# First block of a three-block model: loads, transposes, norm, projection, bias rows and gelu as one stage

### What does this kernel compute?

```python
h = _rms_norm(x, attn_norm[l])                 # x * rsqrt(mean(x*x, -1) + eps) * gain
proj = h @ w_in[l]
q, kc, vc, ks_, vs, kw, vw, gl, uv = jnp.split(proj, SPLITS, axis=-1)
...                                            # head norms of q, k_slc, k_win; compressed keys and values
gates = sigmoid(gl.reshape(B, T, G, R, N_BRANCH))
o_nsa = _nsa(q, k_cmp, v_cmp, k_slc, v_slc, k_win, v_win, gates, rel_bias)
o_sgu = _sgu(uv, sgu_norm[l], sgu_w[l], sgu_b[l])   # begins with gelu(uv)
x = x + jnp.concatenate([o_nsa, o_sgu], axis=-1) @ w_out[l]
```

### What does the change do?

One stage, `begin_stage`, takes the place of seven (loads, flip, norm, projection, bias rows, activation, with the small columns). Loads are issued in another order: identity, ones, `x` in four pieces, the bias tables, the first small rows, the first two weight pieces, then the rest. Bias rows are made ahead of the transposes of `x`. Squares are summed by token (four matmuls with one column of ones for each of eight tiles), so that root and reciprocal have 128 x 4 elements; four scaled identities and a matmul with ones spread the result over the partitions, into bank 6. The first half of the projection's first columns goes by feature tiles, each as it is ready. The projection has five banks instead of eight; ScalarE instead of VectorE stores its results and applies gelu on the way. The eight bias products and three jobs of small transposes stand between the projection's matmuls, on banks 5 and 7. Loops over blocks of columns are unrolled. `Columns` is moved up in the file, otherwise as before; `project`, `bias_stage`, `activation_stage`, `load_stage`, `input_parts` and `load_columns` are removed (not shown).

```diff
--- before.py
+++ after.py
...
+    def bank(self, n):
+        return self.core.bank(n % self.banks)
...
+    def multiply(self, pe, s, rider):
+        c, half = divmod(s, 2)
+        self.units.wait_split(pe, c, half)
+        for m in range(4):
+            n = 4 * c + m
+            if half == 0 and n >= self.banks:
+                pe.wait_ge(self.stored, n - self.banks + 1)
+            for k in range(KD // 2):
+                mm = self.passes(c, half, m, k)
+            if half or m == 3:
+                self.units.used(mm, half)
+            rider.on_tensor(pe, s, m)
...
+    def multiply_first(self, pe, rider, ready):
+        self.units.wait_split(pe, 0, 0)
+        for k in range(KD // 2):
+            ready(pe, k)
+            for m in range(4):
+                mm = self.passes(0, 0, m, k)
+        self.units.used(mm, 0)
+        ready(pe, KD - 1)
+        rider.on_tensor(pe, 0, 3)
...
+class Begin:
+    JOB_BANKS = (5, 7)
...
+        self.slots = [(2 + n // 2, 1 + n % 2 * 2) for n in range(Q_HEADS + len(others[1]))]
...
+    def load_first(self, sp):
+        for dst, src in self.constants[0:2]:
+            sp.dma_start(dst, src).then_inc(self.constants_in, 16)
+        x = self.a["x"][0].rearrange("(t p) d -> p t d", p=P)
+        for t in range(TT):
+            sp.dma_start(self.xt[:, t, :], x[:, t, :]).then_inc(self.x_in, 16)
+        sp.dma_start(self.table[0:REL_BUCKETS, :], self.a["rel_bias"]).then_inc(self.bias_in, 16)
+        sp.dma_start(self.buckets[0:REL_BUCKETS + 1, :], self.a["buckets"]).then_inc(self.bias_in, 16)
+        sp.dma_start(self.back, self.a["reversed"]).then_inc(self.bias_in, 16)
+        for dst, src in self.cols_loads:
+            sp.dma_start(dst, src).then_inc(self.cols_in, 16)
...
+    def load_rest(self, sp):
+        sp.wait_ge(self.rows_stored, 2)
+        sp.dma_start(self.rows_dram, self.rows[0:Q_HEADS, :]).then_inc(self.rows_saved, 16)
+        for dst, src in self.constants[2:] + self.others[0]:
+            sp.dma_start(dst, src).then_inc(self.rest_in, 16)
+        sp.wait_ge(self.rows_saved, 16)
+        for h in range(Q_HEADS):
+            sp.dma_start(self.shifted[:, h, :], bass.AP(self.rows_dram.tensor, h * BIAS_ROW, [[1, P], [1, T]])
+                         ).then_inc(self.shifted_in, 16)
...
+    def turn(self, pe):
+        nc, core = self.core.nc, self.core
+        pe.wait_ge(self.bias_in, 48)
+        pe.wait_ge(self.table_ready, 1)
+        n = REL_BUCKETS + 1
+        for c, (lo, w) in enumerate([(0, T), (T, BIAS_ROW - T)]):
+            nc.tensor.matmul(core.bank(6 + c)[0:Q_HEADS, 0:w], self.table[0:n, :], self.buckets[0:n, lo:lo + w],
+                             start=True, stop=True).then_inc(self.rows_made, 1)
+        pe.wait_ge(self.constants_in, 32)
+        pe.wait_ge(self.x_in, 16 * TT)
+        for k in range(KD):
+            if k >= 6:
+                pe.wait_ge(self.rows_stored, k - 5)
+            for t in range(TT):
+                mm = nc.tensor.transpose(core.bank(k)[:, t * P:(t + 1) * P], self.xt[:, t, k * P:(k + 1) * P], self.ident)
+            mm.then_inc(self.turned, 1)
...
+    def total_up(self, pe):
+        nc, core = self.core.nc, self.core
+        pe.wait_ge(self.squared_act, 2)
+        pe.wait_ge(self.squared_dve, 2)
+        for k in range(KD):
+            pe.wait_ge((self.squared_act, self.squared_dve)[k % 2], k // 2 + 1)
+            for t in range(TT):
+                mm = nc.tensor.matmul(core.bank(t)[:, 0:1], self.sq[:, k, t * P:(t + 1) * P], self.ones[:, 0:1],
+                                      start=(k == 0), stop=(k == KD - 1))
+        mm.then_inc(self.total, 1)
+        pe.wait_ge(self.cols_in, 16 * len(self.cols_loads))
+        self.turn_rows(self.cols_job, core.bank(4)).then_inc(self.cols_turned, 1)
...
+    def spread_out(self, pe):
+        for t in range(TT):
+            pe.wait_ge((self.diag_dve, self.diag_act)[t // 2], t % 2 + 1)
+            mm = self.core.nc.tensor.matmul(self.core.bank(6)[:, t * P:(t + 1) * P], self.ones, self.diag[:, t, :],
+                                            start=True, stop=True)
+        mm.then_inc(self.spread, 1)
...
+    def on_tensor(self, pe, s, m):
+        for n, slot in enumerate(self.slots):
+            if slot == (s, m):
+                if n >= 2:
+                    pe.wait_ge(self.kept, n - 1)
+                if n < Q_HEADS:
+                    if n == 0:
+                        pe.wait_ge(self.shifted_in, 16 * Q_HEADS)
+                    mm = self.core.nc.tensor.matmul(self.job_bank(n), self.back, self.shifted[:, n, :], start=True, stop=True)
+                else:
+                    if n == Q_HEADS:
+                        pe.wait_ge(self.rest_in, 16 * (len(self.constants) - 2 + len(self.others[0])))
+                    mm = self.turn_rows(self.others[1][n - Q_HEADS], self.job_bank(n))
+                mm.then_inc(self.made, 1)
...
+    def keep_even(self, act):
+        nc = self.core.nc
+        for k in range(0, KD, 2):
+            act.wait_ge(self.turned, k + 1)
+            nc.scalar.copy(self.core.x[:, k, :], self.core.bank(k)).then_inc(self.kept_act, 1)
+            nc.scalar.activation(self.sq[:, k, :], self.core.bank(k), ACT.Square).then_inc(self.squared_act, 1)
+        nc.scalar.activation(self.warm, self.ones[:, 0:1], ACT.Sqrt)
...
+    def root(self, act):
+        nc = self.core.nc
+        act.wait_ge(self.mean_ready, 1)
+        nc.scalar.activation(self.stat[:, 1, :], self.stat[:, 0, :], ACT.Sqrt).then_inc(self.root_ready, 1)
+        act.wait_ge(self.inverted, 1)
+        for t in (2, 3):
+            nc.scalar.activation(self.diag[:, t, :], self.ident, ACT.Copy, scale=self.stat[:, 2, t:t + 1]
+                                 ).then_inc(self.diag_act, 1)
...
+    def round(self, act, k):
+        act.wait_ge(self.whole, k + 1)
+        self.core.nc.scalar.activation(self.core.h_hi[:, k, :], self.full[:, k, :], ACT.Copy).then_inc(self.rounded, 1)
...
+    def keep_odd(self, dve):
+        v = self.core.nc.vector
+        for k in range(1, KD, 2):
+            dve.wait_ge(self.turned, k + 1)
+            x = self.core.x[:, k, :]
+            v.tensor_copy(x, self.core.bank(k)).then_inc(self.kept_dve, 1)
+            dve.wait_ge(self.kept_dve, k // 2 + 1)
+            v.tensor_tensor(self.sq[:, k, :], x, x, ALU.mult).then_inc(self.squared_dve, 1)
...
+    def scales(self, dve):
+        v, s = self.core.nc.vector, self.stat
+        dve.wait_ge(self.total, 1)
+        v.tensor_scalar(s[:, 0, :], self.core.psum[:, 0:TT, 0:1].rearrange("p t c -> p (t c)"), 1.0 / D, EPS, ALU.mult, ALU.add
+                        ).then_inc(self.mean_ready, 1)
+        dve.wait_ge(self.cols_turned, 1)
+        sources, dst, scale = self.cols_job
+        v.tensor_copy(dst, self.core.bank(4)[:, 0:dst.shape[1]]).then_inc(self.cols_kept, 1)
+        dve.wait_ge(self.root_ready, 1)
+        v.reciprocal(s[:, 2, :], s[:, 1, :]).then_inc(self.inverted, 1)
+        dve.wait_ge(self.inverted, 1)
+        for t in range(2):
+            v.tensor_scalar(self.diag[:, t, :], self.ident, s[:, 2, t:t + 1], None, ALU.mult).then_inc(self.diag_dve, 1)
...
+    def make(self, dve, k):
+        if k == 0:
+            dve.wait_ge(self.spread, 1)
+            dve.wait_ge(self.cols_kept, 1)
+            dve.wait_ge(self.kept_act, KD // 2)
+        self.core.nc.vector.scalar_tensor_tensor(out=self.full[:, k, :], in0=self.core.x[:, k, :], scalar=self.gain[:, k:k + 1],
+                                                 in1=self.core.bank(6), op0=ALU.mult, op1=ALU.mult).then_inc(self.whole, 1)
...
+    def rest(self, dve, k):
+        dve.wait_ge(self.rounded, k + 1)
+        self.core.nc.vector.tensor_tensor(self.core.h_lo[:, k, :], self.full[:, k, :], self.core.h_hi[:, k, :].bitcast(F32),
+                                          ALU.subtract).then_inc(self.rested, 1)
...
+class FirstColumns(Columns):
...
+        Columns.__init__(self, ring, plan, (None, None, 0), BANKS - RIDER_BANKS, None, sems)
...
+    def store(self, act, c, rider):
+        nc, n, at = self.core.nc, self.width(c), c * BANK
+        for m in range(4):
+            self.units.wait_used(act, 1, 4 * c + m + 1)
+            plain = max(0, min(n, U_COL - at))
+            if plain:
+                ins = nc.scalar.copy(self.pr[:, m, at:at + plain], self.bank(4 * c + m)[:, 0:plain])
+            if plain < n:
+                ins = nc.scalar.activation(self.pr[:, m, at + plain:at + n], self.bank(4 * c + m)[:, plain:n], ACT.Gelu_apprx_tanh)
+            ins.then_inc(self.stored, 1)
...
+def begin_stage(core, weight, pr, gates, **begin):
...
+        @block.sync
+        def _(sp):
+            rider.load_first(sp)
+            for s in range(2):
+                columns.load(sp, s)
+            rider.load_rest(sp)
+            for s in range(2, columns.steps):
+                columns.load(sp, s)
+        @block.tensor
+        def _(pe):
+            rider.turn(pe)
```

(286 more changed lines are left out.)

110 lines of the change are left out of this document (removed).

### What does the profiler show before the change?

How to read it: one execution, slowest core, us unless ns; L and a number is a source line. 1 busy time by engine, 2 the same in 40 slices (tenths; PEclk the granted TensorE clock), 3 DMA queues, 4 the chain that set the end, 5 groups by cost and what they waited for, 6 DMA issues and landing times. The chain is left out here.

```text
span 3439.8 us, 40721 instructions
## 1 busy us (share of the span) xinstructions
PE 3154.7 (92%) x15574; PEld 2629.1 (76%) x15574; DVE 1788.7 (52%) x2623; ACT 1241.3 (36%) x1702; POOL 258.0 (8%) x237
## 2 busy tenths in 40 slices
PE   5848899999988999999879999999899989799997
PEld 4627788788877888888777888878777889688886
DVE  3255476735885533357865333385446364453333
ACT  2124443324355322234463222356344534232221
POOL 0001000000400000004000000001000172000000
PEclk8968999999999999999999999999999989899998
DMA  3210232222212332222123332233133301323321
GB/s 107 65 61 13 74 98 98 86 94 79 86 27 74 98 93 94 94 92 82 37 60 100 98 97 87 85 117 105 63 121 141 126 29 50 122 86 98 98 98 49
DMA packets 182273, 290.76 MB, mean 85 GB/s; under 512 B 12093, under 2 KB 113040, under 8 KB 181609
## 3 DMA queue, kind: packets, MB, share of 16 engines
q1 hardware_dynamic: 182121, 288.71, 25.8%
HBM read 268.61 MB, written 10.60 MB: 81 GB/s over the span
## 5 line engine op out<-in xcount | busy, mean ns | idle before, releaser
L624 DVE TENSOR_TENSOR w_lo<-ring,w_hi 128x2048 fp32r<-128x2048 f32 (+1 forms) x209 | 477.6, 2285 | 585.7 <-ACT w_hi L618 585.4
L343 PE MATMUL psum<-h_hi,w_hi 128*128 128x512 f32 x1824 | 716.8, 393 | 2.4 <-SPq L126 1.5
L345 PE MATMUL psum<-h_hi,w_lo 128*128 128x512 f32 x1824 | 710.0, 389 | 0.0
L344 PE MATMUL psum<-h_lo,w_hi 128*128 128x512 f32 x1824 | 709.9, 389 | 0.0
L618 ACT ACTIVATE w_hi<-ring 128x2048 fp32r<-128x2048 f32 (+1 forms) x209 | 396.2, 1896 | 635.3 <-PE psum L345 624.5
L343 PE MATMUL psum<-s_hi,w_hi 128*128 128x512 f32 x1088 | 435.3, 400 | 53.3 <-DVE w_lo L624 29.9
L345 PE MATMUL psum<-s_hi,w_lo 128*128 128x512 f32 x1088 | 431.6, 397 | 0.0
L344 PE MATMUL psum<-s_lo,w_hi 128*128 128x512 f32 x1088 | 429.9, 395 | 0.0
L343 PEld LDWEIGHTS psum<-h_hi,w_hi 128*128 128x128 f32 x1824 | 342.4, 188 | 82.4 <-issue 10.3
L344 PEld LDWEIGHTS psum<-h_lo,w_hi 128*128 128x128 f32 x1824 | 342.4, 188 | 72.8 <-issue 2.4
L345 PEld LDWEIGHTS psum<-h_hi,w_lo 128*128 128x128 f32 x1824 | 342.3, 188 | 71.6
(11 more groups left out here) (433 smaller groups left out, 3919.4 us busy)
## 6 DMA issues: line engine op xcount, KB each, us to landing
ring<-in_w_in SPq DMA_DIRECT2D x66, 1024.0 KB, 5.1
ring<-in_w_up SPq DMA_DIRECT2D x44, 1024.0 KB, 5.2
ring<-in_w_down SPq DMA_DIRECT2D x33, 1024.0 KB, 4.9
ring<-in_w_gate SPq DMA_DIRECT2D x22, 1024.0 KB, 5.3
ring<-in_w_ffn_in SPq DMA_DIRECT2D x22, 1024.0 KB, 5.1
ring<-in_w_out SPq DMA_DIRECT2D x16, 1024.0 KB, 5.1
ring<-in_w_ffn_down SPq DMA_DIRECT2D x11, 1024.0 KB, 4.9
second_k_hi<-second_k_hi SPq DMA_DIRECT2D x32, 128.0 KB, 2.2
```

The lines of the kernel that those rows point to most:

```text
L343: nc.tensor.matmul(bank, l_hi, r_hi, start=start, stop=False)
L344: nc.tensor.matmul(bank, l_hi, r_lo, start=False, stop=False)
L345: return nc.tensor.matmul(bank, l_lo, r_hi, start=False, stop=stop)
L624: self.core.nc.vector.tensor_tensor(lo, self.core.raw(s, a)[:, :, 0:n], hi.bitcast(F32), ALU.subtract).then_inc(r.split[s], 1)
```

### How long did it take before?

| | before |
|---|---|
| time, median of 3 runs (lowest to highest) | 3427.3 us (3427.09 to 3433.63) |
| profiled execution: time; span of its trace | 3441.54 us; 3439.8 us |
| busy share of the span: TensorE, VectorE, ScalarE, GpSimd | 92%, 52%, 36%, 8% |

### Faster or slower?

New time over old: 0.9887, so faster.

| | before | after |
|---|---|---|
| time, median of 4 runs (lowest to highest) | 3430.47 us (3427.09 to 3446.87) | 3395.18 us (3387.03 to 3402.20) |
| profiled execution: time; span | 3441.54; 3439.8 us | 3402.20; 3400.4 us |
| start of the head norms in the trace | 187.58 us | 150.41 us |

The ratio of after to before is 0.9887 (95% interval 0.9862 to 0.9912): 39 us by the ratio, 35 by the medians, 37.2 by the point at which the unchanged head norms begin. That last point is the sharpest measure, since behind it the code is the same. Each trace is one execution: in the six profiled ones of this study the rest took between 3239 and 3256 us, in no order that follows from the changes.

A forecast was written before the change was run, and what follows sets the result against it. Bound by a barriered chain until 51.4 us, TensorE until 152.55, then a light tail to 187.6; changed, projection ends about 142.6 us plus 3.5 us tail: 146, 41 us saved, 3386 us predicted, range 3377 to 3398.

The forecast's parts named there:

- The bias work: In the merged projection: eight bias products at 1.2 us at most, about 7 us for eight at full clock.
- The tail: Behind the projection: one gelu store, a table load, the sigmoid of 0.28 us and the barrier, about 3.5 us.
- The front: Ahead of the projection: transposes from about 14 us, sums by token by 27.5, spread reciprocal 30.5, projection from about 32.5.
- the duration of the sums: In the front, between transposes from about 14 us and the spread reciprocal at 30.5: sums by token done by 27.5.
- The last normed tile: In the projection's first half: ready at about 46 us, behind sixteen VectorE passes, ScalarE's rounding and one weight split.
- The end of the projection: After the last normed tile: 88.6 us of projection, eight bias products, 1 us of small transposes; end about 142.6 us.
- The saving of 41 us: Stage end at 146 us against 187.6, nearly all on the path, since later stages are unchanged.
- The strongest way to a slower kernel: TensorE at half clock through the merged projection: 88.6 us takes twice as long, about 3474 us; slower 0.02.
- fewer barriers: Rival for the whole gain, named with the experiments: one more stage would cost 2 to 4 us; no chance given.
- A steadier clock: Rival on TensorE's clock, named with the experiments: one more stage would cost 2 to 4 us; no chance given.
- the norm by token made the gain: Rival in the front, named with the experiments: without it head norms start about 5 us later; no chance given.

### Why was the prediction right, and which two terms were off?

The main cause of the 37.2 us by which the head norms, the first unchanged stage, start sooner is that work which ran by itself behind or ahead of the projection now runs beside other work. With the bias work alone put back into a stage of its own the head norms started at 168.7 us instead of 150.4, so its riding is worth 18.3 us. With gelu and sigmoid apart as well they started at 171.9, so that gelu during the stores is worth 3.2 us there, some 4.6 by estimate when 1.4 us of transfers that came sooner in that execution are taken off. The merged front alone (loads, transposes, norm, first half of the projection by tiles) is worth 15.7 us, since before the change the head norms started at 187.6. The three add up to 37.2. Which part of the front brings how much was read from the traces and not tried apart: before, TensorE began the projection at 51.4 us, 10.9 behind the first normed tile; after, it began 0.15 behind it, and this start at the first tile is the largest part.

- The bias work: predicted as serial time exchanged for eight products, reckoned at about 7 us together. Right: the changed projection lasts 110.9 us, and 103.7 without the eight products, 7.2 us. Their data came in time: TensorE had no wait for the shifted rows, where the stage by itself waits 11.4 us for them.
- The tail: predicted as one gelu store, a table load, the sigmoid and a barrier, 3.5 us. It took 3.0, from the last matmul's end at 147.4 us to the head norms at 150.4.
- The front: predicted with transposes from 14 us, sums by token done at 27.5, first projection matmul at 32.5. The transposes came at 13.7, but the sums ended at 31.1 and the first matmul stood at 36.5. The first step that failed is the duration of the sums: the predicted end left them 7.8 us from their start at 19.7, and they took 11.4. The granted clock fell to 0.5 (1.2 GHz instead of 2.4) between 22 and 24 us, while TensorE had done nothing but one-column matmuls since 19.8 us. With the sums over 128 columns, the only edit, the clock stayed at 1.0 through them, they took 7.3 us, and the head norms came at 143.7 us, 6.7 sooner. The Trainium skill ("TensorE: Matmul & The Clock Gate", section "What's actually happening") says that the clock goes by how busy TensorE has recently been. The traces agree where TensorE stood idle: with the mean taken by products over 512 columns, as before the change, it waited 6.9 us ahead of the projection, and the clock was at 0.50 when the projection began. In the sums by token the engine's records were busy in 2.00 of 2.00 us as the clock fell, so busy records alone did not keep it, and the measurement decides.
- The last normed tile was taken to bound the first half of the first block of columns, at about 46 us, 13.5 behind the first matmul. This is the second step that failed: the tile was ready at 47.5, only 11.0 behind the first matmul, and TensorE, with thirteen matmuls 0.43 us apart at the low clock instead of 0.23, needed until 50.4. With the sums over 128 columns TensorE bounded that half as well, at 43.6 us, with the last tile ready at 42.0.
- The end of the projection, predicted at 142.6 us, came at 147.4: the second half of the first columns began 4.4 us late, and the rest took 97.0 us where 96.6 were reckoned. The saving of 41 us came out at 37.2 on the trace (35 by the medians, ratio 0.9887 with an interval of 0.9862 to 0.9912). The sums with their clock were worth 6.7 us, more than the whole shortfall, and the tile that did not bound gave 2.4 back. That the two errors partly cancelled is luck.
- The strongest way to a slower kernel, a projection at half the clock throughout, did not happen: from 44 us to the projection's end the granted clock was 1.0.

That fewer barriers made the gain is refuted for the bias work, 18.3 us for one more stage; in the front the barriers were not tried apart, but before the change only 1.3 us lay between the last normed tile and the first projection matmul. A steadier clock is at most a small part: the changed projection starts with thirteen matmuls at the low clock's spacing, where before there were six, and of the 18.3 us some 3 by estimate are the low clock of the stage apart, whose eight products took 10.0 us there and 7.2 as riders. That the norm by token made the gain is refuted too: with the norm by feature in the same merged stage the head norms came at 147.1 us, 3.3 sooner than with the change as it is. What stays open is why the rest of the kernel, unchanged, took between 3239 and 3256 us from one profiled execution to the next; this spread is as large as most effects here, which are therefore read from the start of the head norms in the trace. The totals are no finer: with the bias work apart the median was 11.3 us above the changed kernel's, though the head norms started 18.3 us later.

### What carries over to other kernels?

Look for stages in which TensorE waits for a round trip through DRAM, and let their few products ride in a long stage of matmuls: the wait of 11.4 us vanished, and a rider cost 0.9 us. When a reduction is turned so that its products have one column, look at the granted clock during it and behind it, as wider operands that do needless work can end sooner: here 128 columns instead of one let the next unchanged stage begin 6.7 us sooner. Let a long run of matmuls begin at the first tile that is ready, which the traces put at 10.7 us here. Measure a small change of one stage by where the next unchanged stage begins, since the whole kernel's time varied by more than several of these effects.

### What did the runs show of the hardware?

TensorE's granted clock fell from 1.0 to 0.5 during uninterrupted one-column matmuls, with 128 x 128 stationary tiles loaded for each; with 128 columns and the same loads it did not. The same 64 instructions took 11.41 us with one column and 7.31 us with 128; in the two other kernels with one-column sums they took 11.43 and 11.50.

The clock column reads 1.00 from the start of the trace, before TensorE has done anything, and there the pace does not fit it. With the bias stage apart, where 32 transposes are TensorE's first work, six to seven instructions ran in each microsecond from 11 to 16 us, and twelve in the next, with the column at 1.00 throughout. That the clock was low until then is argued from the pace and not shown.
